# Where the attention's probabilities are multiplied by their reciprocal sum: VectorE or ScalarE

## What was changed

The two multiplies of a pair leave VectorE's program and stand in ScalarE's, as a Copy with the reciprocal as its scale, in the same step of the program. They wait for the reciprocal, which stays on VectorE.

```diff
@@ -1105,6 +1105,9 @@
                         act.wait_ge(s_b, UNITS_G)
                     act.activation(pb[:, u % 4, 0:WIN + 1], s8[:, u % 4, 0:WIN + 1], ACT.Exp, bias=nm[0:GRP, u % 4:u % 4 + 1], scale=-1.0,
                                    accum_out=rsum[0:GRP, u % 4:u % 4 + 1]).then_inc(s_pe, 1)
+                for u in att_pair(d - 4):
+                    act.wait_ge(s_rden, u // 2 + 1)
+                    act.activation(pb[:, u % 4, 1:WIN + 1], pb[:, u % 4, 1:WIN + 1], ACT.Copy, scale=rden[0:GRP, u % 4:u % 4 + 1]).then_inc(s_pn, 1)
                 if d == GATED_AT + 1:
                     act.wait_ge(s_gg, 1)
                     act.activation(ag[:, 0:8, 0], og[:], ACT.Copy).then_inc(s_aghi, 1)
@@ -1392,8 +1395,6 @@
                         c = slice(u % 4, u % 4 + 2)
                         dve.wait_ge(s_pe, u + 2)
                         dve.reciprocal(rden[0:GRP, c], rsum[0:GRP, c]).then_inc(s_rden, 1)
-                        dve.wait_ge(s_rden, u // 2 + 1)
-                    dve.tensor_scalar(pb[:, u % 4, 1:WIN + 1], pb[:, u % 4, 1:WIN + 1], rden[0:GRP, u % 4:u % 4 + 1], None, ALU.mult).then_inc(s_pn, 1)
                 for u in att_pair(d - 1):
 
                     h = att_head(u)
```

## What the kernel has to compute

```python
def banded_attention(q, k, v, sinks, q_pos, k_pos, k_valid):
    s = jnp.einsum('bnqkgd,bnskd->bnkgqs', q, k).astype(jnp.float32) * (HEAD_DIM ** -0.5)
    ...
    s = s - alibi_slopes()[:, :, None, None] * dist
    ...
    m = jnp.maximum(jnp.max(s, axis=-1, keepdims=True), sink)
    p = jnp.exp(s - m)
    p = p / (jnp.sum(p, axis=-1, keepdims=True) + jnp.exp(sink - m))
    return jnp.einsum('bnkgqs,bnskd->bnqkgd', p.astype(v.dtype), v)
```

## Where the time went without the edit

| | us |
|---|---|
| median of 3 runs (lowest, highest) | 686.38 (685.76, 688.26) |
| the profiled execution | 682.07 |
| its span, slowest core (all cores: 673.8 to 680.0) | 680.0 |
| TensorE matmul busy, whole span | 641.9 (94%) |
| VectorE busy | 529.9 (78%) |
| ScalarE busy | 411.4 (61%) |
| GpSimd busy | 276.7 (41%) |
| the multiply on VectorE, line 1396, 32 times, between 417.9 and 538.4 | 15.7 |
| the exponentials on ScalarE, line 1106, 32 times, between 410.9 and 532.6 | 17.7 |

### One profiled run, no edit

How to read it: one execution, slowest core, us unless ns; L and a number is a source line. 1 busy time by engine, 2 the same in 40 slices (tenths; PEclk the granted TensorE clock), 3 DMA queues, 4 the chain that set the end, 5 groups by cost and what they waited for, 6 DMA issues and landing times.

```text
span 680.0 us, 13635 instructions; the slowest of 8 cores (673.8 to 680.0 us)
## 1 busy us (share of the span) xinstructions
PE 641.9 (94%) x5267; PEld 531.0 (78%) x5274; DVE 529.9 (78%) x766; ACT 411.4 (61%) x731; POOL 276.7 (41%) x235
## 2 busy tenths in 40 slices
PE   4999999999899999999999999999999999888994
PEld 2876777764344799999888998778888998787994
DVE  4978877754757537545999979999999989998885
ACT  6623344665547536535644358788788877776881
POOL 0145442202000033000236259989878625553553
PEclk9999999999899999999999999999999999998997
DMA  8941122536324476765754588777899899899981
GB/s 253 283 133 54 63 62 63 154 106 213 109 81 125 144 210 221 232 182 164 245 179 132 173 273 315 252 259 249 255 324 325 271 317 329 276 288 317 313 313 67
DMA packets 44080, 141.51 MB, mean 208 GB/s; under 512 B 5116, under 2 KB 9852, under 8 KB 43888
## 3 DMA queue, kind: packets, MB, share of 16 engines
q1 hardware_dynamic: 43872, 140.62, 64.1%
q10 hardware_dynamic: 144, 0.02, 0.0%
HBM read 137.80 MB, written 2.82 MB: 207 GB/s over the span
## 4 chain that ended last, share of the span: by engine, by line
PE 52%; POOL 17%; issue 14%; DVE 8%; DMA 4%; ACT 4%; POOLq 0%; DVEq 0%; SPq 0%; ACTq 0%
PE banks L572 16%; PE banks L582 7%; PE banks L658 7%; PE banks L479 7%; POOL s L1634 5%; POOL bias L1633 5%; POOL mb L1578 3%; PE banks L623 2%; DVE low L1176 2%; DMA raw<-in_w_tiles 2%; PE banks L617 2%; POOL yw L1574 2%; ACT parts L949 2%; DMA raw<-in_x_slab 2%; DMA raw<-in_x_pre 1%
## 5 line engine op out<-in xcount | busy, mean ns | idle before, releaser
L1176 DVE TENSOR_TENSOR low<-raw,parts 128x1024 bf16<-128x1024 f32 (+1 forms) x232 | 292.8, 1282 | 69.1 <-ACT parts L949 67.8
L949 ACT ACTIVATE parts<-raw 128x1024 fp32r<-128x1024 f32 (+1 forms) x246 | 254.9, 1047 | 119.1 <-PE banks L582 50.5
L572 PE MATMUL banks<-u_own,parts 128*128 128x272 f32 x1216 | 174.8, 294 | 3.2 <-DVE gate L1298 1.4
L572 PEld LDWEIGHTS banks<-u_own,parts 128*128 128x128 f32 x1216 | 157.4, 188 | 17.1 <-DVE gate L1298 6.6
L582 PE MATMUL banks<-u_b,low 128*128 128x136 bf16 x1216 | 88.6, 223 | 2.5 <-DVE low L1176 2.3
L582 PEld LDWEIGHTS banks<-u_b,low 128*128 128x128 bf16 x1216 | 72.1, 98 | 8.8 <-DVE low L1176 3.9
L479 PE MATMUL banks<-wk_hi,parts 128*128 128x512 f32 x220 | 73.2, 405 | 0.4 <-DVE parts L1176 0.4
L658 PE MATMUL banks<-kd_hi,parts 128*128 128x512 f32 x112 | 65.4, 584 | 3.5 <-DVE ku L1287 3.2
L479 PEld LDWEIGHTS banks<-wk_hi,parts 128*128 128x128 f32 x220 | 41.8, 190 | 15.7 <-issue 4.0
L1646 POOL TENSOR_TENSOR sq<-raw 128x1024 f32<-128x1024 f32 x10 | 24.9, 2488 | 71.1 <-DVE red L1182 71.1
L1550 POOL TENSOR_SCALAR gate<-gate 128x136 f32<-128x136 f32 x32 | 35.3, 1106 | 32.4 <-ACT gate L1069 32.1
(11 more groups left out here) (221 smaller groups left out, 1012.3 us busy)
## 6 DMA issues: line engine op xcount, KB each, us to landing
raw<-in_w_tiles SPq DMA_DIRECT2D x216, 512.0 KB, 5.0
raw<-in_x_pre SPq DMA_DIRECT2D x14, 512.0 KB, 5.1
raw<-in_x_slab SPq DMA_DIRECT2D x16, 448.0 KB, 4.0
raw<-in_w_gk SPq DMA_DIRECT2D x8, 512.0 KB, 10.4
xu_oth<-in_x_oth SPq DMA_DIRECT2D x1, 1472.0 KB, 10.7
xu_own<-in_x_own SPq DMA_DIRECT2D x1, 1088.0 KB, 11.0
x_res<-in_x_own SPq DMA_DIRECT2D x1, 1088.0 KB, 9.0
out_y<-o_out SPq DMA_DIRECT2D x4, 272.0 KB, 2.2
```

What stands on the lines that cost most here:

```text
L572: ins = pe.matmul(out[:, 0:2 * OWN], hi[slot][:, k], flat(ut[:, h * HK + k]), start=first and k == 0, stop=False)
L949: act.activation(flat(hi[slot][:])[:, 0:n], raw[RAW_AT[i]][:, 0:n], ACT.Copy).then_inc(s_hi, 1)
L1176: dve.tensor_tensor(flat(low_place)[:, 0:n], raw[RAW_AT[i]][:, 0:n], flat(hi[slot][:])[:, 0:n].bitcast(f32), ALU.subtract).then_inc(s_lo, 1)
```

## Measured

Change in run time: +2.1%.

The kernel takes 701.2 us (median of 4) against 686.95 us for the kernel before beside it: a ratio of 1.0209, 95% interval 1.0188 to 1.023, 14.25 us slower. In a second set of runs the same change gave 697.62 against 682.31 us, 1.0216 (1.019 to 1.0242). A ratio is not quite the quotient of two medians; they differ by up to 0.2%.

What follows compares the result with a forecast made beforehand. TensorE was taken to set the pace around the attention, with little to spare. A net loss of 0.9 to 1.2 us per pair, 14 to 19 us over 16 pairs, gave 701 us, 8 times in 10 between 690 and 711.

Steps and rivals of the forecast that it cites:

- VectorE's relief: Around the attention, TensorE sets the pace (busy 145.09 of 150 us), so unloading VectorE wins at most some 5 us.
- the moved work: Two multiplies per pair on ScalarE, about 0.8 us, 13 us over 16 pairs, fitting into its idle 27.5 us.
- the rounding comes too late: ScalarE's rounding of the tile's second half ends at 510.1 instead of near 508.0; TensorE stands about 1 us.
- The net per pair: Loss per pair in the attention: 0.9 to 1.2 us, over 16 pairs 14 to 19 us.
- the first pairs: The first attention pairs, which have no tanh yet on ScalarE, were to lose a little less than the others.
- a multiply was put at 0.43 us: Estimated ScalarE time for one multiply of 320 elements, by length from copies of 136 and 1,024 elements.
- VectorE's lag behind TensorE's start of the tile: VectorE's difference, which also gates the tile after, was to start some 1.3 us later than before.
- VectorE makes up a little in the other slot of the pair: After the late difference, VectorE was to regain a little time in the pair's other slot; no size given.
- The way to the other side: ScalarE's larger lead on most pairs hides the wait; VectorE's relief closes most TensorE gaps: about 682.5 us; no separate chance.

## Afterwards

### Why the prediction was right

The forecast was 701 us, between 690 and 711; the change took 701.2 us against 686.95, ratio 1.0209. The main cause of the loss is the place of the multiplies on ScalarE: they wait there for VectorE's reciprocal, and ahead of the rounding that VectorE and TensorE need next. With the same multiplies and the same wait moved behind that rounding the kernel took 678.41 us against 682.21, ratio 0.9939, so it gained where the change had lost. The mechanism was forecast; three sizes were not, and that the sum came within 0.2 us is in part luck. (A pair is two of the 32 attention units; there are 16 pairs, and the time per pair runs from one pair's reciprocal to the next.)

- That TensorE sets the pace before the change, so that VectorE's relief is worth 5 us at most: right but for a little. With the multiplies on neither engine (the division by the sum left out) and no wait on ScalarE the ratio was 0.9933, about 4.6 us; with multiplies by a constant on ScalarE, which do not wait, it was 0.9914, 5.7 us.
- That the moved work fits into ScalarE's idle time and is not what counts: right. This same kernel, with ScalarE's multiplies at the change's place but without the wait for the reciprocal, was faster than the kernel before.
- That the rounding comes too late behind reciprocal, multiplies and tanh: right. TensorE waited 11.8 us for it in the attention, and not at all before. The forecast had about 1 us per pair; it was 0.91 us each time, but only in 13 waits. The forecast put the rounding's end 2.3 us behind the end of the reciprocal (510.1 against 507.78); on the trace of after it is 2.3 us too (VectorE goes on at 509.92, the reciprocal ends at 507.59).
- The net per pair, forecast at 0.9 to 1.2 us: measured 0.90 on average (from 8.01 to 8.91 us). Taken apart by kernels that change one thing at a time: -0.25 for taking the multiplies off VectorE, +0.34 for ScalarE's wait for the reciprocal alone, -0.07 for the multiplies on ScalarE alone (within what the cores differ by), and +0.88 that comes only when the multiplies stand behind that wait.
- That the first pairs, which have no tanh behind them, lose a little less: this was mis-sized, they lose nothing. On the slowest core's trace the first three steps from one reciprocal to the next took 25.36 us before and 25.19 after, the other twelve 94.79 and 108.52, so 1.14 us each; the other cores show the same. The average of 0.90 is this mixture, and its agreement with the forecast hides a loss near the upper end in twelve steps and none in three. The tanh's own 0.30 us on the timeline (508.55 to 508.85) is too short for the difference; what else spares the first pairs is open.
- Another term that was mis-sized: a multiply was put at 0.43 us, scaled by length from a plain copy; it took 0.556. The sum was hardly touched, as the forecast put two of them at 0.8 us in one place and at 0.9 in its timeline; they delay what follows by 0.92. The per-partition scale is a part of it: scaled by a constant the same copy took 0.475 us. The Trainium skill, "ScalarE: Activation LUTs", section "What ACT_TABLE_LOAD costs", has 186 ns + 0.833 ns per element and about 93 ns more for each per-partition operand; for 320 elements that gives, as an estimate, 0.45 and 0.55 us. The trace agrees with both within 6%: 0.475 and 0.556 us.
- VectorE's lag behind TensorE's start of the tile, forecast to grow by 1.3 us: it grew from 0.74 to 2.27 us, by 1.53. That VectorE makes up a little in the other slot of the pair held where it was read: the stretch from one gate sum to the next there took 4.05 us after (512.20 to 516.25) and 4.32 before (511.01 to 515.33).
- The way to the other side that was named, ScalarE's lead hiding the wait, did not happen: ScalarE stood for the reciprocal in all 16 pairs, 25.0 us in sum.

What the forecast saw as a delay of one slot is, by the trace, a ring: each pair's reciprocal stands in VectorE's program behind a difference that waits for what ScalarE rounded behind the last pair's multiplies, and those multiplies waited for the reciprocal before. So ScalarE cannot run ahead again: it waits 25.0 us for VectorE, and VectorE 33.8 us for ScalarE. From the first reciprocal to the last it is now 133.7 or 133.8 us on each of the eight cores, where it was 119.9 to 121.0. Half the dose fits: with one multiply of each pair ahead of the rounding and one behind it a pair took 8.59 us, between 8.10 with ScalarE's wait and no multiply and 8.91 with both multiplies ahead. Whether the ring could be shortened at another place was not tried.

### What to carry to other kernels

Before moving work to an idler engine, look at what stands behind the new place in that engine's program and who is waiting for it: the busy share said that 16 us fit, and they did fit, but together with their wait only behind the rounding. Here a wait for another engine, put into a program that had run ahead, turned two engines into a ring; put such a wait behind the work that the other engine needs from this one. The Trainium skill, "Perfetto Trace Analysis", section "Optimizing Scalar/DVE Operations", says that with a saturated VectorE it may make sense to move some work to ScalarE. Here that lost 2.1% at one place (ratio 1.0209) and won 0.6% at another (0.9939).

### What the runs showed of the hardware

Two things were not expected. The wait and the work cost +0.34 and -0.07 us per pair each by itself, but 1.15 together. And VectorE's multiply of 68 by 320 was on average hardly faster than ScalarE's: 529 ns against 556. It was not so everywhere. In the first 14 pairs, each beside work of GpSimd, VectorE's two multiplies took 0.87 to 1.12 us together; in the last two, with GpSimd all but idle, they took 0.68 us. That GpSimd is the reason was not tried by a run of its own.
